# Hymba-style layer on 8 cores: the squares of six of a tile's eight chunks summed on GpSimd instead of by matmul, in the down and out-projections

## The chip, the cores and the metric

One Trainium2 chip, all 8 of its cores. Each core takes one of the 8 prompts of 2048 tokens and 64 of the 512 sample tokens, so 2112 tokens a core, and runs the same program without talking to the others. The metric is the device time in microseconds of the slowest core; lower is better. Comparisons are made in percent of that time.

## The reference, cut to what matters

One layer, with four RMS norms. The change concerns how the mean of squares of three of them is computed.

```python
def rmsnorm(x, g):
    xf = x.astype(jnp.float32)
    r = lax.rsqrt(jnp.mean(xf * xf, axis=-1, keepdims=True) + RMS_EPS)
    return (xf * r).astype(x.dtype) * g

x = x + 1/2 * SwiGLU_1(rmsnorm(x, ffn1_norm))          # norm 0
h = rmsnorm(x, mix_norm)                               # norm 1
x = x + concat(attention(h), s5(h)) @ w_out
x = x + 1/2 * SwiGLU_2(rmsnorm(x, ffn2_norm))          # norm 2
y = rmsnorm(x, final_norm)                             # norm 3
```

The model width is 1024, the inner width of a SwiGLU is 2816.

## The kernel before, in words

The activations stand transposed: the 1024 features are 8 chunks of 128 partitions, the tokens run along the free axis. `xT_s` holds x in float32. The tokens are cut into five tiles of 512, 512, 384, 384 and 320; tiles 0 and 1 are half 0, with its normalised input in `hA_s`, and tiles 2, 3 and 4 are half 1, in `hB_s`. Both buffers are bfloat16, one row of tokens for each chunk.

**The stages.** A SwiGLU of one half is `ffn` (f, half). It has two passes h = 0 and 1, each over 11 of the 22 inner blocks: first gate and up matmuls (stage g), then the down-projection (stage d): for each output chunk c of 128 features and each tile, 11 matmuls accumulate in PSUM and VectorE adds the result to `xT_s` (`down_group`). The order of the program is: `ffn` of norm 0 on half 0; `ffn` of norm 0 on half 1, with the in-projection, attention and SSM of half 0 laid between its groups (`mixed(0)`); `ffn` of norm 2 on half 0, with the same work of half 1 laid between (`mixed(1)`); and `ffn` of norm 2 on half 1. The last stage of each `mixed`, stage d of pass 1, carries `mix_tail`: the GLU of the SSM, for half 1 also the attention of the sample tokens, then the out-projection, in which 8 matmuls a chunk and tile accumulate and VectorE adds to `xT_s`.

**The squares.** As soon as a chunk of a tile has its last value in one of these projections, ScalarE writes its square in bfloat16 to that chunk's row of `hA_s` or `hB_s` (`square`; it is written one group late, through the list `pend`). `norm_fin` then adds up the eight rows over features with eight matmuls against a matrix `ones_s` of 1/1024, ScalarE takes Ln and Exp(-0.5 ...) of the sum into `rt_s`, and VectorE multiplies x by it and by the gain, chunk by chunk (line 227, `hA_s<-xT_s,norms_s,rt_s`).

**What sets the order.** Each engine runs its own list in the order in which the Python program wrote it, and an instruction that waits holds up all behind it. Weights come by DMAs that convert float32 to bfloat16. They are issued by GpSimd, from the same list: `wf` is a ring of three buffers for the SwiGLU weights, `wm_s` one of two for `wout`. A ring buffer is loaded again as soon as the matmuls that read it are done (`release`). In `mixed(1)` the first two `wout` chunks use the ring, whose buffers until then hold the GLU weights; chunks 2 and 3 go to rows of `hB_s`.

Line 217 is every matmul, 221 every ScalarE instruction, 224 every elementwise operation of two tensors, 227 VectorE's scalar-and-tensor form, 83 every DMA.

Of the kernel before, what the change touches and what calls it, by code (L numbers as in the profile page):

```python
# [6 lines left out]
F32 = mybir.dt.float32  # L7
BF16 = mybir.dt.bfloat16
I32 = mybir.dt.int32
AF = mybir.ActivationFunctionType  # L10
ALU = mybir.AluOpType
# [3 lines left out]
KC = 8  # L15
# [6 lines left out]
TT = [(0, 512), (512, 512), (1024, 384), (1408, 384), (1792, 320)]  # L22
BLK_TILE = [0, 0, 0, 0, 1, 1, 1, 1, 2, 2, 2, 3, 3, 3, 4, 4, 4]
HALF = [[0, 1], [2, 3, 4]]
HBASE = [0, 1024]
HLEN = [1024, 1088]
HN = 256
NOWN = 5
EPS = 1e-6
NEG = -30000.0  # L30
TWO_PI = 2.0 * np.pi
# [165 lines left out]
class Builder:  # L197
# [78 lines left out]
    def alloc(self):  # L276
# [58 lines left out]
        self.a3 = self.aT[:, :].rearrange("p (j t) -> p j t", j=NJH)  # L335
        self.fring = Ring(P, "wfd", [w[:, :] for w in self.wf])
        self.mring = Ring(P, "wmd", [self.wm[:, 0:1024], self.wm[:, 1024:2048]])
        self.tok_x, self.tok_h, self.tok_sq = {}, {}, {}
        self.tok_q, self.tok_k, self.tok_v, self.tok_u, self.tok_y = {}, {}, {}, {}, {}
        self.tok_att = {}  # L340
        self.out_toks = []
# [199 lines left out]
    def square(self, kc, ti, eng='act', o=0, n=None):  # L541
# [7 lines left out]
            t = self.tt(h, x, x, ALU.mult, waits=w)  # L549
        self.tok_sq[(kc, ti)] = t  # L550

    def norm_fin(self, gi, ti, bank, final=False, o=0, n=None):

        n = TT[ti][1] if n is None else n
        ms = self.ps[bank]
        for kc in range(KC):
            t_mm = self.mm(ms[:, :n], self.ones[:], self.hs(kc, ti)[:, o:o + n], kc == 0, kc == KC - 1,
                           waits=[self.tok_sq[(kc, ti)], self.t_const] + (self.psr[bank] if kc == 0 else []),
                           signal=(kc == KC - 1))
        rb = (ti + (o > 0)) % 2  # L560
        rt = self.rt[rb]
        t_s = self.act(rt[:, :n], ms[:, :n], AF.Ln, waits=[t_mm, self.t_const] + self.rt_rd[rb], bias=self.epst[:, 0:1], scale=1.0)
        self.psr[bank] = [t_s]
        t_r = self.act(rt[:, :n], rt[:, :n], AF.Exp, waits=[t_s], scale=-0.5)
        yield None
        for kc in range(KC):
            x = self.xs(kc, ti)[:, o:o + n]
            dst = x if final else self.hs(kc, ti)[:, o:o + n]
            t = self.stt(dst, x, self.norms[:, gi, kc:kc + 1], rt[:, :n], ALU.mult, ALU.mult,
                         waits=[t_r, self.t_norms, self.tok_x[(kc, ti)]])  # L570
            if final:
                self.tok_x[(kc, ti)] = t
            else:
                self.tok_h[(kc, ti)] = t
            self.rt_rd[rb] = [t]
            yield 0.15 + 0.6 * n / 512.0
# [27 lines left out]
    def ffn(self, f, half, pre=None, last=False):  # L604
        tiles = HALF[half]
        cnt = 0
        for h in range(2):
# [16 lines left out]
            for idx, grp in enumerate(order):  # L624
# [5 lines left out]
                n = TT[ti][1]  # L630
# [10 lines left out]
                for u, kc in steps:  # L641
                    for i, s in enumerate(bk):
                        b = (0, 2, 1, 3, 4, 5)[2 * s + u]
                        wt = [wts[grp[i][0]][1]] + self.psr[b] if kc == 0 else []
                        t = self.mm(self.ps[b][:, :n], w4[i][:, u, kc, :], self.hs(kc, ti), kc == 0, kc == KC - 1,
                                    waits=wt + [self.tok_h[(kc, ti)]], signal=(kc == KC - 1))
# [30 lines left out]
            for c in range(KC):  # L677
                wv, t_w, wi = self.feed.take()
                wv = wv[:, 0:NJH * 128]
                wv3 = wv.rearrange("p (j n) -> p j n", j=NJH)  # L680
                for ti in tiles:
                    t_y = self.down_group(c, ti, wv3, t_w, tok_a, cnt % nb)
                    cnt += 1
                    for a in pend:
                        self.square(*a)
                    pend = [(c, ti)] if h == 1 else []
                    yield 'd', h, NJH * TT[ti][1] / 2400.0 + 0.03
                self.feed.release(wi, t_y)
            for a in pend:
                self.square(*a)  # L690
            self.aT_rd = t_y

    def down_group(self, c, ti, wv3, t_w, tok_a, b, o=0, n=None):
# [498 lines left out]
    def mix_tail(self, half):  # L1192
# [75 lines left out]
        for c in range(KC):  # L1268
            wv, t_w, wi = wchunk[c]
            wv3 = wv.rearrange("p (k n) -> p k n", k=8)  # L1270
            for ti in tiles:
                l0, n = TT[ti][0] - HBASE[half], TT[ti][1]
                b = 4 + cnt % 4
                cnt += 1
                bl = [k for k in range(17) if BLK_TILE[k] == ti]
                for i in range(8):
                    rhs = self.q[:, i, l0:l0 + n] if i < 4 else self.yS[i - 4][:, l0:l0 + n]
                    wt = []
                    if i == 0:
                        wt = [t_w] + self.psr[b] + [self.tok_att[k] for k in bl]  # L1280
                    if i == 4:
                        wt = [tok_s[(k, ti)] for k in range(4)]
                    t_y = self.mm(self.ps[b][:, :n], wv3[:, i, :], rhs, i == 0, i == 7, waits=wt, signal=(i == 7))
                t_x = self.stt(self.xs(c, ti), self.ps[b][:, :n], 0.25, self.xs(c, ti), mult, add, waits=[t_y, self.tok_x[(c, ti)]])
                self.tok_x[(c, ti)] = t_x
                self.psr[b] = [t_x]
                for a in pend:
                    self.square(*a)
                pend = [(c, ti)]
                yield 1.75 * n / 512.0  # L1290
            if wi is not None:
                self.mring.release(wi, t_y)
                if ringed:
                    load_ring(ringed.pop(0))
        for a in pend:
            self.square(*a)
        self.mix_free = t_y
        yield None
        gens = []
# [466 lines left out]
```

How the kernel before makes its waits and increments, by code:

```python
    def replay(self, eng, engine):  # L91
        for fn, ws, tok, inc in self.q[eng]:
            for sem, val in ws:
                engine.wait_ge(sem, val)
            if fn is None:
                continue
            ins = fn(engine)
            if tok is not None:
                ins.then_inc(tok[0], inc)
```

## Time and profile before

| | |
|---|---|
| time, median of 3 runs (lowest to highest) | 1285.89 us (1284.39 to 1286.25) |
| the profiled execution's own time | 1286.74 us |
| its span, on its slowest core, core 0 | 1285.2 us |
| spans of the 8 cores | 1274.6 to 1285.2 us |
| TensorE matmuls busy | 1222.4 us, 95% of the span |
| VectorE busy | 669.7 us, 52% |
| ScalarE busy | 395.6 us, 31% |
| GpSimd busy | 121.6 us, 9%, 212 instructions |
| mean granted clock of TensorE, core 0 | 0.990 of full speed |

TensorE is busy almost throughout, so a matmul taken out can shorten the program, but only where TensorE is not waiting for something soon after. GpSimd has the most room; what it has is mostly DMA issues. The 5% in which TensorE is idle stand in few places: at the start, and around the norms.

### The profile page before, as it was taken

What the parts mean: (1) busy time and instruction counts of PE and PEld (TensorE: products, weight loads), DVE (VectorE), ACT (ScalarE), POOL (GpSimd) and SP (SyncE); (2) the same over time, 40 slices, a digit from 0 to 9 for tenths busy, and PEclk for the clock granted to TensorE, in tenths of its full rate; (3) what the DMA queues carried; (4) which work ended last, traced back from release to release, by engine and by line L of the source; (5) the groups of instructions that cost most, each with busy time, mean ns of one, the idle gap of its engine ahead of it and who ended that gap; (6) DMA issues with size and microseconds to landing.
All of it is one profiled execution on the core that took longest, in us unless ns stands there. A gap on an engine that the chain in (4) does not pass through costs nothing.

```text
span 1285.2 us, 21439 instructions; the slowest of 8 cores (1274.6 to 1285.2 us)
## 1 busy us (share of the span) xinstructions
PE 1222.4 (95%) x7709; PEld 663.8 (52%) x7790; DVE 669.7 (52%) x1357; ACT 395.6 (31%) x687; POOL 121.6 (9%) x212
## 2 busy tenths in 40 slices
PE   5999999999999899999899899999998999999997
PEld 1444444445564466655446443344454556666666
DVE  3467755462586358743541286668743453332226
ACT  3435211642224422233342113441243332101123
POOL 2112110110000000010100000000011000110000
PEclk9999999999999999999999999999999999999999
DMA  8778844462443245344452253344345235764443
GB/s 196 141 147 182 163 79 68 73 105 43 91 95 70 35 75 99 70 68 67 69 91 40 60 108 55 69 81 99 65 79 88 50 82 117 138 116 73 67 97 141
DMA packets 46423, 117.35 MB, mean 91 GB/s; under 512 B 7720, under 2 KB 12232, under 8 KB 46032
## 3 DMA queue, kind: packets, MB, share of 16 engines
q0 software_dynamic: 27792, 80.79, 38.9%
q1 hardware_dynamic: 18528, 35.18, 8.8%
q8 instruction: 65, 1.06, 0.3%
q14 instruction: 38, 0.31, 0.1%
HBM read 183.39 MB, written 15.37 MB: 155 GB/s over the span
## 4 chain that ended last, share of the span: by engine, by line
PE 83%; DVE 7%; issue 4%; ACT 4%; DMA 2%; DVEq 0%; SPq 0%; ACTq 0%; POOLq 0%
PE ps L217 74%; PE psy L217 8%; ACT rt_s L221 2%; DVE hA_s L227 1%; ACT L221 1%; DMA xT_s<-xT 1%; DVE xT_s L227 1%; DMA wf<-wgu 1%; DVE hB_s L227 1%; DVE hA_s L224 1%; ACT sg_s L221 1%; DMA wm_s<-wout 1%; DVE hB_s L224 0%; DVE rt_s L224 0%; DVE rt_s L227 0%
## 5 line engine op out<-in xcount | busy, mean ns | idle before, releaser
L217 PE MATMUL ps<-hB_s,wf 128*128 128x384 bf16 (+1 forms) x2112 | 329.1, 317 | 3.1 <-ACT sg_s L221 1.8
L217 PE MATMUL ps<-hA_s,wf 128*128 128x512 bf16 x1339 | 305.4, 386 | 11.8 <-DVE xT_s L227 3.9
L221 ACT ACTIVATE sg_s<-ps 128x512 f32<-128x512 f32 (+3 forms) x286 | 148.9, 535 | 509.0 <-PE ps L217 423.2
L217 PE MATMUL ps<-aT_s,wf 128*128 128x512 bf16 (+4 forms) x1607 | 299.9, 341 | 3.7 <-DVE xT_s L227 2.1
L224 DVE TENSOR_TENSOR aT_s<-ps,sg_s 128x512 bf16<-128x512 f32 (+2 forms) x220 | 130.5, 596 | 297.4 <-PE ps L217 247.6
L217 PEld LDWEIGHTS ps<-hB_s,wf 128*128 128x128 bf16 x2112 | 205.9, 98 | 123.3 <-issue 6.3
L217 PEld LDWEIGHTS ps<-aT_s,wf 128*128 128x128 bf16 x1628 | 154.4, 98 | 141.7 <-issue 16.8
L217 PEld LDWEIGHTS ps<-hA_s,wf 128*128 128x128 bf16 x1376 | 135.3, 99 | 176.6 <-issue 24.3
L227 DVE SCALAR_TENSOR_TENSOR xT_s<-ps,xT_s 128x384 f32<-128x384 f32 (+4 forms) x188 | 108.0, 577 | 173.2 <-PE ps L217 172.7
L83 POOL DMA_DIRECT2D wf<-wgu x87 | 46.4, 533 | 661.5 <-PE ps L217 634.4
L221 ACT ACTIVATE hB_s<-xT_s 128x384 bf16<-128x384 f32 (+3 forms) x104 | 47.4, 476 | 82.3 <-DVE xT_s L227 82.3
L221 ACT ACT_TABLE_LOAD x38 | 48.8, 1283 | 61.0 <-PE ps L217 32.2
L83 POOL DMA_DIRECT2D wf<-wd x59 | 31.3, 531 | 360.0 <-PE ps L217 337.3
L221 ACT ACTIVATE hA_s<-xT_s 128x512 bf16<-128x512 f32 x56 | 34.9, 626 | 67.6 <-DVE xT_s L227 47.4
L221 ACT ACTIVATE rt_s<-rt_s 128x512 f32<-128x512 f32 (+5 forms) x64 | 41.2, 643 | 36.2 <-DVE rt_s L227 24.2
L224 DVE TENSOR_TENSOR mix_s<-mix_s 128x256 f32<-128x256 f32 (+1 forms) x111 | 42.4, 382 | 11.2 <-ACT mix_s L221 1.6
L224 DVE TENSOR_TENSOR hA_s<-hA_s 128x256 f32<-128x256 f32 (+2 forms) x92 | 44.9, 515 | 4.9 <-DVE hA_s L224 0.5
L224 DVE TENSOR_TENSOR hB_s<-hB_s 128x256 f32<-128x256 f32 (+2 forms) x94 | 44.6, 512 | 3.5
L227 DVE SCALAR_TENSOR_TENSOR hB_s<-xT_s,norms_s,rt_s 128x384 bf16<-128x384 f32 (+1 forms) x72 | 37.2, 588 | 5.4 <-ACT rt_s L221 5.4
L217 PE MATMUL ps<-mix_s,wm_s 128*128 128x384 bf16 (+2 forms) x165 | 33.2, 353 | 3.4 <-DMA wm_s<-wout 3.2
L227 DVE SCALAR_TENSOR_TENSOR hA_s<-xT_s,norms_s,rt_s 128x512 bf16<-128x512 f32 x48 | 32.7, 746 | 6.6 <-ACT rt_s L221 6.6
L217 PE MATMUL psy<-mix_s,wm_s 128*128 128x512 bf16 (+2 forms) x149 | 29.6, 342 | 0.2
(177 smaller groups left out, 831.3 us busy)
## 6 DMA issues: line engine op xcount, KB each, us to landing
wf<-wgu POOLq DMA_DIRECT2D x87, 512.0 KB, 6.1
wf<-wd POOLq DMA_DIRECT2D x59, 352.0 KB, 4.9
scr_tab<-hB_s SPq DMA_DIRECT2D x8, 512.0 KB, 7.4
hA_s<-scr_tab SPq DMA_DIRECT2D x16, 256.0 KB, 4.4
hB_s<-scr_tab SPq DMA_DIRECT2D x16, 256.0 KB, 3.8
yT<-xT_s SPq DMA_DIRECT2D x8, 512.0 KB, 4.4
xT_s<-xT SPq DMA_DIRECT2D x4, 768.0 KB, 6.5
aT_s<-win POOLq DMA_DIRECT2D x12, 256.0 KB, 14.2
```

Source lines behind the costliest of these rows:

```text
L83: self.q[eng].append((lambda e: e.dma_start(out=out, in_=in_), ws, tok, 16))
L217: return self.P.op('pe', lambda e: e.matmul(out, lhsT, rhs, start=start, stop=stop, skip_group_check=skip), waits=waits, signal=signal)
L221: return self.P.op('act', lambda e: e.activation(out=out, in_=in_, func=func, **kw), waits=waits)
L224: return self.P.op(eng, lambda e: e.tensor_tensor(out=out, in0=in0, in1=in1, op=op), waits=waits)
L227: return self.P.op('dve', lambda e: e.scalar_tensor_tensor(out=out, in0=in0, scalar=scalar, in1=in1, op0=op0, op1=op1), waits=waits)
```

## The change

In the three places that called `square` after a projection (twice in `ffn`, and in `mix_tail`), `square_sum` is called. For chunks 6 and 7 it does what was done before. For chunks 0 to 5 ScalarE writes the square in float32, with a tile's n tokens as two pieces of n/2 that fill two chunk rows of the bfloat16 buffer; from chunk 1 on GpSimd adds it to a running sum in rows 0 and 1, and the fifth addition writes bfloat16 to row 2. Squares alternate between rows 2, 3 and rows 4, 5, so a square waits for the addition before the last. `norm_fin` sums rows 6, 7 and then 2: three matmuls for eight. Norm 0, and the last tiles of norm 3 (`down_last`), stay as they were. That is 12 tiles: 0 and 1 for norms 1, 2 and 3, and 2, 3 and 4 for norms 1 and 2.

```diff
+NSUM = 6
...
+    def square_sum(self, kc, ti):
+        if kc >= NSUM:
+            self.square(kc, ti)
+            return
+        hf = 0 if ti < 2 else 1
+        t0, n = TT[ti]
+        l0 = (t0 - HBASE[hf]) // 2
+        f = self.hf[hf].bitcast(F32).rearrange("p (k t) -> p k t", k=KC)
+        row = lambda k: f[:, k:k + 2, l0:l0 + n // 2]
+        two = lambda ap: ap.rearrange("p (a t) -> p a t", a=2)
+        dst = row(0) if kc == 0 else row(2 + 2 * (kc % 2))
+        t = self.act(dst, two(self.xs(kc, ti)), AF.Square,
+                     waits=[self.tok_x[(kc, ti)]] + self.h_free[hf] + ([self.tok_add[(kc - 2, ti)]] if kc > 2 else []))
+        if kc > 0:
+            out = two(self.hs(2, ti)) if kc == NSUM - 1 else row(0)
+            t = self.tt(out, row(0), dst, ALU.add, waits=[t, self.tok_add[(kc - 1, ti)]], eng='pool')
+        self.tok_add[(kc, ti)] = t
...
     def norm_fin(self, gi, ti, bank, final=False, o=0, n=None):
...
-        for kc in range(KC):
-            t_mm = self.mm(ms[:, :n], self.ones[:], self.hs(kc, ti)[:, o:o + n], kc == 0, kc == KC - 1,
-                           waits=[self.tok_sq[(kc, ti)], self.t_const] + (self.psr[bank] if kc == 0 else []),
-                           signal=(kc == KC - 1))
+        rows = [(kc, self.tok_sq.get((kc, ti))) for kc in range(KC)]
+        if (NSUM - 1, ti) in self.tok_add:
+            rows = rows[NSUM:] + [(2, self.tok_add.pop((NSUM - 1, ti)))]
+        for i, (kc, t_q) in enumerate(rows):
+            t_mm = self.mm(ms[:, :n], self.ones[:], self.hs(kc, ti)[:, o:o + n], i == 0, i == len(rows) - 1,
+                           waits=[t_q, self.t_const] + (self.psr[bank] if i == 0 else []), signal=(i == len(rows) - 1))
...
                     for a in pend:
-                        self.square(*a)
+                        self.square_sum(*a)
```

The additions enter GpSimd's list between the DMA issues. In the kernel before, GpSimd's list in stage d of pass 1 of `mixed(1)`, from the loads for the sample attention on (`hB_s<-cKT`, `hB_s<-cV` are its cached keys and values, `wf<-wd` down weights, `wout` out-projection weights), reads:

```order
L83 DMA hB_s<-cKT 128x2048
L83 DMA hB_s<-cV 128x2048
L83 DMA wf<-wd 128x1408 x4
L83 DMA wm_s<-wout 128x1024 x2
L83 DMA hB_s<-wout 128x1024 x2
L83 DMA wm_s<-wout 128x1024
L83 DMA wf<-wd 128x1408
```

In the changed kernel the same stretch reads:

```order
L84 DMA hB_s<-cV 128x2048
L84 DMA wf<-wd 128x1408
L225 TENSOR_TENSOR hA_s<-hA_s 128x2x256
L84 DMA wf<-wd 128x1408
L225 TENSOR_TENSOR hA_s<-hA_s 128x2x256 x2
L84 DMA wf<-wd 128x1408
L225 TENSOR_TENSOR hA_s<-hA_s 128x2x256 x2
L84 DMA wf<-wd 128x1408
L225 TENSOR_TENSOR hA_s<-hA_s 128x2x256 x2
L84 DMA wm_s<-wout 128x1024 x2
L84 DMA hB_s<-wout 128x1024 x2
L84 DMA wm_s<-wout 128x1024
```

Seven additions of tiles 0 and 1 (chunk 1 of both to chunk 3 of both, and chunk 4 of tile 0) now stand ahead of the first loads of `wout`; the last two stand between them and the `wf<-wd` before.

On TensorE nothing moves; only counts fall. At the end of the same stage and the start of the next `ffn`, where the norms of tiles 2, 3 and 4 (`psy<-hB_s,ones_s`) and of tile 0 for the output (`psy<-hA_s,ones_s`) stand, the list before reads:

```order
L217 MATMUL psy<-mix_s,wm_s 128x320 x8
L217 MATMUL psy<-hB_s,ones_s 128x384 x16
L217 MATMUL psy<-hB_s,ones_s 128x320 x8
L217 MATMUL ps<-hB_s,wf 128x384 x32
L217 MATMUL psy<-hA_s,ones_s 128x512 x8
```

and in the changed kernel:

```order
L218 MATMUL psy<-mix_s,wm_s 128x320 x8
L218 MATMUL psy<-hB_s,ones_s 128x384 x6
L218 MATMUL psy<-hB_s,ones_s 128x320 x3
L218 MATMUL ps<-hB_s,wf 128x384 x32
L218 MATMUL psy<-hA_s,ones_s 128x512 x3
```

Five matmuls of each tile are gone, and the rest stand where they stood.

## Rows read from the trace of the kernel before

**Rows 1.** Timeline of TensorE, first in-projection (start us, us busy, engine line op names count, [idle before <-releaser])

```profile
275.85 1.02 PE L217 MATMUL ps<-hA_s,wm_s 128*128 128x512 bf16 x4
...
279.59 1.18 PE L217 MATMUL ps<-hA_s,wm_s 128*128 128x512 bf16 x3 [0.75 <-DVE hA_s L227]
```

**Rows 2.** Timelines of VectorE and of ScalarE, same place

```profile
261.71 8.01 DVE L227 SCALAR_TENSOR_TENSOR hB_s<-xT_s,norms_s,rt_s 128x384 bf16<-128x384 f32 x16
...
269.80 1.28 ACT L221 ACT_TABLE_LOAD   x1 [0.77 <-DVE hB_s L227]
```

**Rows 3.** Busy by stretch (us each, busy (x count) per engine, granted clock, DMA)

```profile
280.50:283.90 3.40, 3.18 (x12) 1.45 (x12) 0.00 (x0) 0.63 (x2) 0.00 (x0) 0.59 0.11 19
626.40:639.70 13.30, 8.99 (x57) 5.38 (x55) 13.30 (x22) 3.27 (x7) 5.04 (x10) 0.95 0.36 60
...
974.00:976.00 2.00, 2.00 (x8) 0.97 (x7) 0.56 (x1) 0.05 (x1) 0.00 (x0) 0.50 0.17 31
```

**Rows 4.** The same stretch as the first of rows 3, on core 3

```profile
280.50:283.90 3.40, 3.40 (x24) 2.08 (x23) 0.00 (x0) 1.15 (x3) 0.00 (x0) 1.00 0.00 0
```

**Rows 5.** Timeline of TensorE, norm 2 of tiles 0 and 1

```profile
620.88 3.62 PE L217 MATMUL psy<-hA_s,ones_s 128*128 128x512 bf16 x16
...
639.89 8.98 PE L217 MATMUL ps<-hA_s,wf 128*128 128x512 bf16 x29 [2.01 <-DVE xT_s L227]
```

**Rows 6.** Timeline of ScalarE, same place

```profile
626.76 0.87 ACT L221 ACTIVATE hB_s<-xT_s 128x320 bf16<-128x320 f32 x2
```

**Rows 7.** VectorE and GpSimd beside each other in the setup of `ffn` (0, 0)

```profile
100.02 0.42 DVE L224 TENSOR_TENSOR mix_s<-mix_s 128x256 f32<-128x256 f32 x1
...
101.38 1.74 DVE L224 TENSOR_TENSOR mix_s<-mix_s 128x256 f32<-128x256 f32 x1
...
101.77 1.05 POOL L224 TENSOR_TENSOR hB_s<-hB_s,phi_s 128x512 int32<-128x512 int32 x1
```

**Rows 8.** Timelines of TensorE and ScalarE, second in-projection

```profile
648.71 2.76 PE L217 MATMUL psy<-hB_s,ones_s 128*128 128x384 bf16 x16
...
656.44 0.97 PE L217 MATMUL ps<-hB_s,wm_s 128*128 128x384 bf16 x5 [0.42 <-ACT sg_s L221]
...
654.30 1.28 ACT L221 ACT_TABLE_LOAD   x1
```

**Rows 9.** Timeline of TensorE, norm 2 of half 1 and after

```profile
1021.91 1.25 PE L217 MATMUL psy<-hB_s,ones_s 128*128 128x320 bf16 x8 [1.12 <-ACT rt_s L221]
...
1035.43 3.63 PE L217 MATMUL ps<-hB_s,wf 128*128 128x384 bf16 x24 [1.12 <-DVE aT_s L224]
```

**Rows 10.** Timelines of ScalarE and VectorE, same place

```profile
1019.89 1.28 ACT L221 ACT_TABLE_LOAD   x1
...
1022.56 12.26 DVE L227 SCALAR_TENSOR_TENSOR hB_s<-xT_s,norms_s,rt_s 128x384 bf16<-128x384 f32 x24 [3.77 <-ACT rt_s L221]
```

**Rows 11.** Timeline of TensorE, norm 3 of tile 1

```profile
1077.94 1.67 PE L217 MATMUL psy<-hA_s,ones_s 128*128 128x512 bf16 x7
1079.45 31.89 PE L217 MATMUL ps<-hB_s,wf 128*128 128x320 bf16 x208
```

**Rows 12.** Timelines of TensorE, ScalarE and GpSimd, first loads of `wout` in `mixed(1)`

```profile
964.48 4.91 PE L217 MATMUL ps<-aT_s,wf 128*128 128x512 bf16 x21
972.61 4.44 PE L217 MATMUL ps<-mix_s,wm_s 128*128 128x384 bf16 x16 [3.22 <-DMA wm_s<-wout]
...
967.91 0.63 ACT L221 ACTIVATE hA_s<-xT_s 128x512 bf16<-128x512 f32 x1 [1.17 <-DVE xT_s L227]
...
965.19 1.05 POOL L83 DMA_DIRECT2D wm_s<-wout  x2 [1.65 <-PE psy L217]
```

**Rows 13.** The same place on core 2: GpSimd, then TensorE

```profile
961.41 1.06 POOL L83 DMA_DIRECT2D wm_s<-wout  x2 [1.64 <-PE psy L217]
...
965.70 2.76 PE L217 MATMUL ps<-mix_s,wm_s 128*128 128x384 bf16 x16
```

**Rows 14.** Span and mean granted clock of core 3

```profile
core 3: 1283.5 us, clock 0.990
```

More of the change, by code:

```diff
@@ L337, in alloc @@
         self.mring = Ring(P, "wmd", [self.wm[:, 0:1024], self.wm[:, 1024:2048]])
-        self.tok_x, self.tok_h, self.tok_sq = {}, {}, {}
+        self.tok_x, self.tok_h, self.tok_sq, self.tok_add = {}, {}, {}, {}
         self.tok_q, self.tok_k, self.tok_v, self.tok_u, self.tok_y = {}, {}, {}, {}, {}
@@ L689, in ffn @@
             for a in pend:
-                self.square(*a)
+                self.square_sum(*a)
             self.aT_rd = t_y
@@ L1287, in mix_tail @@
                 for a in pend:
-                    self.square(*a)
+                    self.square_sum(*a)
                 pend = [(c, ti)]
@@ L1295, in mix_tail @@
         for a in pend:
-            self.square(*a)
+            self.square_sum(*a)
         self.mix_free = t_y
```

## The prediction

> **What bounds the kernel now.** The table of engines first: TensorE is busy 95% of the span, so the sixty matmuls that go are on the busiest engine. What they are worth is read place by place, so I took the TensorE timeline around each norm next, and for every wait there the timeline of the engine that ends it. The reader is to see three kinds of place. After norm 1 of half 0 TensorE waits for VectorE, several times in a row, the last time 0.75 us [rows 1]. In norm 3 of tile 1 it runs on for 31.89 us without a gap [rows 11]. And in `mixed(1)` it stands 3.22 us for the first `wout` chunk, whose load GpSimd issues [rows 12]. Then come the rows by stretch for the granted clock, and last the other cores, since the metric is the slowest of eight.
>
> **What is removed, place by place.** One 512-column matmul of a norm costs 1.51 / 7 = 0.216 us from start to start [rows 11]; 384 and 320 columns by the same rate 0.162 and 0.135. Five go per tile: 6 x 5 x 0.216 + 4 x 5 x 0.162 + 2 x 5 x 0.135 = 11.1 us of TensorE work. A gain is only what no later wait takes back.
>
> *A, norm 1 of tiles 0 and 1: 2.16 us of work, gain 0.* The first in-projection matmuls start at 275.85 and are held by `hA_s` chunks until 279.59 [rows 1]. Those chunks follow a ScalarE table load at 269.80 that waited for VectorE, which was in 8.01 us of `hB_s` work since 261.71 [rows 2], before any of the removed matmuls. So TensorE comes 2.16 us sooner and waits 2.16 us longer.
>
> *B, norm 2 of tiles 0 and 1: gain 1.5.* The pair takes 16 matmuls at 620.88 [rows 5], ten go. VectorE then has no gap from 626.40 to 639.70 [rows 3], and TensorE waits for the end of that, to 639.89 [rows 5]. Its block begins when TensorE ends the group behind the norms, so it moves 2.16 forward; the Ln and Exp of tile 0 move only 5 x 0.216 = 1.08, but they have that much room. Against it stands one addition, of chunk 5 of tile 4. Its square is in the pair at 626.76, behind the Exp of both tiles [rows 6], so the addition falls into VectorE's block. The rows of GpSimd and VectorE side by side show what that does: an operation of 0.42 us with two SBUF inputs took 1.74 when a GpSimd operation of 1.05 us ran beside it (101.38 + 1.74 is 0.3 us after 101.77 + 1.05) [rows 7]. Priced by length, 320 of 512 columns of 1.05, this is 0.7. I take 2.16 - 0.7 = 1.5, between 2.2 (falls into a gap) and 1.1 (a whole 1.05).
>
> The Trainium skill (SBUF — State Buffer, the rules on the shared port pair) says that a VectorE instruction with two SBUF inputs and a GpSimd instruction that reads SBUF exclude each other for their whole length. By that rule, the trace agrees: 1.74 for 0.42. The same rule says that VectorE's additions from PSUM into `xT_s`, with one SBUF input, are left alone; no row of this trace shows one beside a GpSimd addition.
>
> *C, norm 1 of half 1: 2.3 us of work, gain 0.* The 16 matmuls at 648.71 and the 8 for tile 4 go down to 6 and 3, but the in-projection waits at 656.44 for ScalarE's Silu, which comes after a table load at 654.30 in an unbroken ScalarE chain [rows 8].
>
> *D, norm 2 of half 1 and norm 3 of tile 0: 3.4 us of work, gain 0.* ScalarE starts its table load at 1019.89 without idle time before it, VectorE then has 12.26 us of `hB_s` work from 1022.56 [rows 10], and TensorE waits for what follows that until 1035.43 [rows 9].
>
> *E, norm 3 of tile 1: gain 1.08*, five matmuls in a stretch without waits [rows 11].
>
> **What is added.** Sixty GpSimd additions, near 1.05 us for 512 elements by the nearest row, int32 products [rows 7], so some 50 us on an engine that is 9% busy. The squares stay on ScalarE in number and length. What counts is the order: an addition waits for a square, and GpSimd's DMA issues wait behind it. In `ffn` (0, 0), and in `mixed(0)`, the buffers have 4 us and more between landing and use, and a delay of 1 to 3.5 us is hidden; if that cover went, each would cost its excess, and I keep 0 to 0.5 for all of them.
>
> *F, the first `wout` loads of `mixed(1)`: loss 2.9.* Before, they are issued at 965.19, as soon as the GLU matmuls are done [rows 12]. Now seven additions stand ahead, and the last waits for the square of chunk 4, tile 0. That is the ScalarE row at 967.91, ended at 968.54 [rows 12]; its own addition takes 1.05, so the issue comes at 969.6, 4.4 us later. TensorE ends its last group before the out-projection at 964.48 + 4.91 = 969.39 [rows 12] and has nothing else in its list. From issue to first use took 972.61 - 965.19 = 7.4 us on core 0 [rows 12] and at most 965.70 - 961.41 = 4.3 on core 2, where TensorE did not wait [rows 13]. So the new wait is 0.2 + 4.3 = 4.5 at the least and 0.2 + 7.4 = 7.6 at the most, and up to 0.9 more if VectorE's products with two SBUF inputs hold the additions up: 4.5 to 8.5, against 3.2 now. I take 6.1, near the middle since two core rows give the ends and nothing places it nearer to one: +2.9 (from +1.3 to +5.3).
>
> *The clock.* After the 3.2 us wait, sixteen 384-column matmuls took 4.44 us on core 0 [rows 12] and 2.76 on core 2, which had not waited [rows 13]; the granted clock was 0.50 in 974 to 976 [rows 3], the 1.2 GHz level. That is 1.7 us a time. On core 0 a wait of 6 us may keep it low up to twice as long: +0.8 at F (0 to 1.7). At C the added idle time of 2.3 us may bring a drop where there is none: +0.9 (0 or 1.7). At A core 0 had one already, 0.59 in 280.5 to 283.9 [rows 3], after waits that left core 3 at 1.00 [rows 4]; so I take 0 for core 0 (0 to 1.7), and 1.7 for core 3, whose waits grow by 2.16. At D the room up to 1035.43 takes it.
>
> The Trainium skill (TensorE: Matmul & The Clock Gate, the part on the clock gate) says that an idle TensorE falls to 1.2 GHz and that activity brings back 2.4. It speaks against this change: idle time put in place of filler is not free. The rows agree at F; without the rule the sum would be 1.7 lower.
>
> **Sum on core 0:** A 0, B -1.5, C +0.9, D 0, E -1.1, F +2.9, clock at F +0.8: +2.0. Core 3, 1283.5 long [rows 14], gains its own drop at A and comes up level, and the slowest of several level cores lies higher than one of them: +0.8. The profiled execution of 1286.74 (span 1285.2 and 1.5 around it) becomes 1289.5. That execution lay 0.85 above the median of the runs, so the median goes to **1288.7**. Ends: -2.2 - 1.1 + 1.3 = -2.0 gives 1283.9; 1.7 - 1.1 + 1.7 + 0.5 - 1.1 + 5.3 + 1.7 + 0.8 = +9.5 gives 1295.4.
>
> **Rivals.** *1. The removal counts in full (faster, 1285.9 - 11.1 = 1274.8).* One mechanism: TensorE is the bound at all norms, and the chunks it waits for come earlier by as much as the matmuls. For it: 95% busy. Against it: ScalarE and VectorE start their parts at A and D at times that no removed matmul sets [rows 2, 10]. It decides where the table load at 269.80 would have waited for TensorE. Chance 0.03.
>
> *2. The load at F is hidden (faster).* Only B and E count: -2.6 to -3.2, 1283.0. It decides from the point where the seventh addition ends before 965.2, that is, if the square of chunk 4 came 4.4 us sooner. Against it: that square waits for a down group which TensorE itself runs after the GLU matmuls [rows 12]. Or the loads land in less than 4.3. Chance 0.08.
>
> *3. F bites at its short end and no further drop comes (no change).* -1.5 - 1.1 + 1.3 to +2.0, about 1285. For it: core 2's landing [rows 13], and the issue now finds the `wf` load done. Against: on the slow cores the landing was the longest. Chance 0.33.
>
> *4. Long landing and drops in all places (slower still).* F at +5 and three drops: 1294. For it: the long wait on core 0. Chance 0.11. That the additions take twice 1.05 adds 1 us at F and belongs here.
>
> **How the numbers follow.** My forecast, slower by about 3 us, has 0.45. What a measurement of this kernel can tell from no change is 0.2%, 2.6 us: faster is below 1283.3, slower above 1288.5. Faster: rivals 1 and 2 without the latter's edge, 0.10. Same: rival 3, the edge of 2, and a fifth of the forecast's own spread below 1288.5, less what of rival 3 lies above: 0.39. Slower: 0.51. The range 1283.5 to 1293.5 leaves out rival 1, half of 2, and the upper half of 4, and holds the forecast's own of 1286 to 1292.
>
> **What would show it.** In the profile after: no wait but the longer one at A (2.2 us more between 273.7 and 279.6); the wait for `wm_s<-wout` at 4.5 to 8.5 us on all cores, with GpSimd's issue right behind an addition and about 4.4 us after the GLU matmuls; a VectorE operation near 1.4 us instead of 0.7 in the block of B; clocks of 0.5 after A, C and F on cores that had none. If that `wout` wait stays near 3 us, F is wrong and the time falls to 1283. If TensorE's start at 279.6 moves forward, A is wrong.

## The result, and the profile after

| | before | changed |
|---|---|---|
| median of 21 runs each, on one chip | 1285.45 us | 1291.36 us |
| the profiled execution's own time | 1286.74 us | 1289.04 us |
| span of the slowest core | 1285.2 us | 1287.3 us (core 6) |
| TensorE busy | 1222.4 us | 1218.6 us |
| GpSimd busy, instructions | 121.6 us, 212 | 189.4 us, 272 |

The ratio of the times is 1.0033, with a 95% interval from 1.0021 to 1.0044: slower by about 4.3 us, where 3 were forecast. It leaves out the executions in which some cores ran at a much lower clock, 3 of 21 before and 9 of 21 changed, which the medians of the table contain, so their difference of 5.9 us is not the effect of the change. The busy shares and the largest new groups, from the page of the changed kernel (its slowest core, 6); the last two rows end with the idle time ahead of the group:

```profile
PE 1218.6 (95%) x7730; PEld 658.4 (51%) x7730; DVE 678.0 (53%) x1357; ACT 395.3 (31%) x687; POOL 189.4 (15%) x272
...
L225 POOL TENSOR_TENSOR hA_s<-hA_s 128x512 f32<-128x512 f32 (+1 forms) x30 | 39.0, 1303 | 42.3 <-ACT hA_s L222 42.1
L218 PE MATMUL ps<-mix_s,wm_s 128*128 128x384 bf16 (+2 forms) x168 | 33.6, 352 | 7.2 <-DMA wm_s<-wout 7.1
```

An addition of 512 float32 takes 1.30 us in the mean (1.26 at the shortest, up to 1.58), and one wait for `wout` costs 7.1 us. TensorE has sixty matmuls less, but its busy time fell by 3.8 us, not 11.1 (on another core, it is true): those that are left run more at the lower clock, whose mean over the span is 0.986 on core 6 where core 0 of before had 0.990. (This is line 218 for every matmul; each line number of before is one higher now.)

**Where the time went, by stretch.** I cut TensorE's timeline on each core where the norm matmuls start (`ones_s`) and where the GLU of `mixed(1)` starts, and took the mean of the eight cores. The matmuls between two marks are the same in both kernels but for those removed. Microseconds:

```
                                          before   after   change
start to norm 1 of tiles 0, 1             265.90   265.83    -0.1
to norm 2 of tiles 0, 1       (A)         352.29   353.47    +1.2
to norm 1 of half 1           (B)          27.64    25.33    -2.3
to the GLU of mixed(1)        (C)         294.46   294.51     0.0
to norm 2 of half 1           (F)          72.03    78.81    +6.8
to norm 3 of tile 1           (D)          59.76    59.75     0.0
to the last matmul            (E)         202.00   200.93    -1.1
```

Two stretches gain 3.4 us together, two lose 8.0, and two lie level although matmuls went from them. The mean over cores is 4.6 us longer. The two slowest cores differ by 2.1 only, in part because the wait at F was long just on the slowest cores of the profiled execution of before, and is long on all now.

**F.** GpSimd and then TensorE on core 6 (start us, us busy, engine, line, operation, names, count, and in brackets the idle time before it and what ended it), answering to [rows 12, 13]:

```profile
968.07 2.85 POOL L225 TENSOR_TENSOR hA_s<-hA_s 128x512 f32<-128x512 f32 x2 [4.26 <-ACT hA_s L222]
970.87 1.10 POOL L84 DMA_DIRECT2D wm_s<-wout  x2
...
962.65 1.25 PE L218 MATMUL psy<-mix_s,wm_s 128*128 128x320 bf16 x8
963.74 4.91 PE L218 MATMUL ps<-aT_s,wf 128*128 128x512 bf16 x22
975.78 4.26 PE L218 MATMUL ps<-mix_s,wm_s 128*128 128x384 bf16 x16 [7.13 <-DMA wm_s<-wout]
```

The issue stands right behind an addition, 970.87 - 962.65 = 8.22 us after the start of the last GLU matmuls; on the eight cores this is 8.21 or 8.22, and it was 1.79 or 1.80 before. So it is 6.4 us later, on every core. The wait is 5.90 to 7.71 us, 6.5 in the mean; before it was 0 to 3.22 and 1.35 in the mean.

Why it is 6.4 and not 4.4 stands in the lists of ScalarE and VectorE. On core 6, the kernel before:

```profile
958.25 1.95 DVE L227 SCALAR_TENSOR_TENSOR mix_s<-hB_s,mix_s 128x384 bf16<-128x384 f32 x4
...
960.58 1.28 ACT L221 ACT_TABLE_LOAD   x1 [1.53 <-DVE mix_s L224]
...
963.53 0.64 ACT L221 ACTIVATE hA_s<-xT_s 128x512 bf16<-128x512 f32 x1
965.35 0.63 ACT L221 ACTIVATE hA_s<-xT_s 128x512 bf16<-128x512 f32 x1 [1.17 <-DVE xT_s L227]
```

and the changed kernel, whose places are 1.82 us later in time (962.65 against 960.83 for the last GLU matmuls):

```profile
960.07 4.11 DVE L228 SCALAR_TENSOR_TENSOR mix_s<-hB_s,mix_s 128x384 bf16<-128x384 f32 x4
...
960.44 2.85 POOL L225 TENSOR_TENSOR hA_s<-hA_s 128x512 f32<-128x512 f32 x2 [7.60 <-ACT hA_s L222]
...
964.26 1.28 ACT L222 ACT_TABLE_LOAD   x1 [3.32 <-DVE mix_s L228]
...
967.21 1.16 ACT L222 ACTIVATE hA_s<-xT_s 128x512 f32<-128x512 f32 x2
```

Four GLU products of VectorE, which read two SBUF operands, take 4.11 us in place of 1.95 beside two additions (960.44 + 2.85). ScalarE's table load waits for them, 3.32 for 1.53, and so the square of tile 1's chunk 3, which stood alone 1.8 us ahead of the last, now comes straight before it. Two additions of 1.4 us are left behind the squares where I had counted one of 1.05. In numbers: the last square ends 967.21 + 1.16 - 962.65 = 5.72 us after the start of the last GLU matmuls, and ended 965.35 + 0.63 - 960.83 = 5.15 after it before; from its end to the issue it is now 2.5 us. Of the 2.0 us by which the issue is later than forecast, 0.6 are the later square and 1.4 the additions.

**The clock at F.** Granted clock on core 6 (per stretch: its length, busy us and count of TensorE, weight loads, VectorE, ScalarE and GpSimd, then clock, DMA share, GB/s):

```profile
974.00:976.00 2.00, 0.22 (x1) 0.14 (x2) 0.00 (x0) 0.00 (x0) 0.00 (x0) 0.50 1.10 202
976.00:980.00 4.00, 4.00 (x17) 2.04 (x16) 0.56 (x1) 0.52 (x1) 0.00 (x0) 0.64 0.77 143
980.00:983.00 3.00, 3.00 (x21) 1.84 (x19) 1.51 (x3) 1.51 (x3) 1.06 (x2) 1.00 0.00 0
```

0.50 is the 1.2 GHz level. The sixteen matmuls behind the wait took 4.26 us here, 2.76 on a core that had not waited [rows 13]. Of the 6.8 us of this stretch 5.2 are the wait, and 1.3 of the other 1.6 are these sixteen matmuls, which take 4.63 us in the mean of the cores and took 3.37.

**A.** TensorE on core 6, then on core 3, answering to [rows 1, 4]:

```profile
268.10 1.46 PE L218 MATMUL psy<-hA_s,ones_s 128*128 128x512 bf16 x6
...
276.85 1.02 PE L218 MATMUL ps<-hA_s,wm_s 128*128 128x512 bf16 x4 [2.09 <-ACT sg_s L222]
...
280.58 2.10 PE L218 MATMUL ps<-hA_s,wm_s 128*128 128x512 bf16 x9 [0.75 <-DVE hA_s L228]
```

```profile
263.87 1.46 PE L218 MATMUL psy<-hA_s,ones_s 128*128 128x512 bf16 x6
...
272.62 1.10 PE L218 MATMUL ps<-hA_s,wm_s 128*128 128x512 bf16 x4 [2.10 <-ACT sg_s L222]
...
276.36 4.00 PE L218 MATMUL ps<-hA_s,wm_s 128*128 128x512 bf16 x9 [0.54 <-DVE hA_s L228]
```

The 2.16 us taken out come back as a wait of 2.09 to 2.3 us on every core. On four cores of eight (1, 3, 4 and 7) the nine matmuls behind it take about 4.00 us in place of 2.10. On core 1 the granted clock there is 0.50:

```profile
281.00:285.00 4.00, 4.00 (x10) 1.52 (x11) 0.00 (x0) 0.60 (x1) 0.00 (x0) 0.50 0.06 10
```

**B and E.** TensorE and VectorE on core 6, answering to [rows 3, 5, 11]:

```profile
620.46 1.46 PE L218 MATMUL psy<-hA_s,ones_s 128*128 128x512 bf16 x6
...
637.91 2.72 PE L218 MATMUL ps<-hA_s,wf 128*128 128x512 bf16 x6 [2.01 <-DVE xT_s L228]
...
623.81 0.56 DVE L228 SCALAR_TENSOR_TENSOR xT_s<-ps,xT_s 128x384 f32<-128x384 f32 x1 [2.59 <-PE ps L218]
624.29 3.33 DVE L228 SCALAR_TENSOR_TENSOR hA_s<-xT_s,norms_s,rt_s 128x512 bf16<-128x512 f32 x4
...
1080.97 0.81 PE L218 MATMUL psy<-hA_s,ones_s 128*128 128x512 bf16 x3
```

From the first norm matmul to the end of VectorE's block it is now 637.91 - 620.46 = 17.45 us, and was 639.89 - 620.88 = 19.01 [rows 5]: 1.56 less. The first four `hA_s` products take 3.33, 0.6 more than the 2.73 that this row has without an addition beside it. Behind the block the next 29 matmuls up to the norm take less too, 7.87 us in the mean of the cores (7.74 to 8.06) where they took 8.64 (7.76 to 9.11). That is the clock: after the same wait of 2.01 us the granted clock over them was 0.70 on core 0 before, and is 0.80 on core 6 now. At E five matmuls are gone, and 1.07 us with them.

**C and D.** At both TensorE waits longer than before, and starts again no sooner:

```profile
645.65 1.14 PE L218 MATMUL psy<-hB_s,ones_s 128*128 128x384 bf16 x6
...
653.38 0.97 PE L218 MATMUL ps<-hB_s,wm_s 128*128 128x384 bf16 x5 [2.73 <-ACT sg_s L222]
...
655.99 4.62 PE L218 MATMUL ps<-hA_s,wf 128*128 128x512 bf16 x16
...
1025.16 0.57 PE L218 MATMUL psy<-hB_s,ones_s 128*128 128x320 bf16 x3 [2.33 <-ACT rt_s L222]
1026.58 7.04 PE L218 MATMUL ps<-hB_s,wf 128*128 128x384 bf16 x32 [0.85 <-DVE hB_s L228]
...
1038.68 3.63 PE L218 MATMUL ps<-hB_s,wf 128*128 128x384 bf16 x24 [0.52 <-DVE aT_s L225]
```

Sixteen 512-column matmuls take 4.62 us after C, 3.62 where the clock is full; on this core the granted clock was

```profile
656.00:661.00 5.00, 5.00 (x21) 2.19 (x20) 0.00 (x0) 4.19 (x6) 0.00 (x0) 0.80 0.26 51
```

and 1.00 over the same matmuls before. So 10 to 20 us behind the mark, and counted from it, every core of the changed kernel lies 1.1 to 1.3 us later than its own trace of before, and from 20 to 80 us 0.5 to 0.7 later. Further on single cores lie from 2.9 us earlier to 2.2 later, and at the GLU the eight come to 0.0 in the mean (-1.2 to +2.2). At D 32 matmuls take 7.04 against 5.36, and the wait for `aT_s` falls from 1.12 [rows 9] to 0.52: the room there takes the clock too.

### The profile page after: what moved, and what is told of

Its sections match the earlier page's. It is cut to its first block, busy times and chain, and to the rows that moved or that the text cites. A ratio compares the mean times of both kernels' runs of the same rounds, so it can differ in the third digit from the quotient of the medians.

```text
span 1287.3 us, 21585 instructions; the slowest of 8 cores (1280.5 to 1287.3 us)
## 1 busy us (share of the span) xinstructions
PE 1218.6 (95%) x7730; PEld 658.4 (51%) x7730; DVE 678.0 (53%) x1357; ACT 395.3 (31%) x687; POOL 189.4 (15%) x272
## 3 DMA queue, kind: packets, MB, share of 16 engines
q8 instruction: 64, 1.05, 0.3%
## 4 chain that ended last, share of the span: by engine, by line
PE 81%; DVE 8%; issue 4%; ACT 4%; DMA 2%; DVEq 0%; SPq 0%; ACTq 0%; POOL 0%; POOLq 0%
PE ps L218 73%; PE psy L218 8%; ACT L222 2%; DMA xT_s<-xT 2%; ACT rt_s L222 1%; DVE hA_s L228 1%; DVE hB_s L228 1%; DVE xT_s L228 1%; DVE hA_s L225 1%; DVE mix_s L225 1%; ACT sg_s L222 1%; DMA wf<-wgu 1%; DVE hB_s L225 0%; DVE rt_s L225 0%; DVE mix_s L228 0%
## 5 line engine op out<-in xcount | busy, mean ns | idle before, releaser
L218 PE MATMUL ps<-hA_s,wf 128*128 128x512 bf16 x1376 | 310.6, 386 | 8.2 <-DVE xT_s L228 3.3
L222 ACT ACTIVATE hB_s<-xT_s 128x384 bf16<-128x384 f32 (+5 forms) x104 | 47.5, 476 | 85.2 <-DVE xT_s L228 85.2
L222 ACT ACTIVATE hA_s<-xT_s 128x512 f32<-128x512 f32 (+1 forms) x56 | 34.6, 626 | 68.2 <-DVE xT_s L228 41.6
L225 POOL TENSOR_TENSOR hA_s<-hA_s 128x512 f32<-128x512 f32 (+1 forms) x30 | 39.0, 1303 | 42.3 <-ACT hA_s L222 42.1
```

What stands on the lines that cost most here:

```text
L218: return self.P.op('pe', lambda e: e.matmul(out, lhsT, rhs, start=start, stop=stop, skip_group_check=skip), waits=waits, signal=signal)
L222: return self.P.op('act', lambda e: e.activation(out=out, in_=in_, func=func, **kw), waits=waits)
L225: return self.P.op(eng, lambda e: e.tensor_tensor(out=out, in0=in0, in1=in1, op=op), waits=waits)
```

## The experiments

Each was timed against the kernel before, and the ratio with its 95% interval is what counts. The line "by stretch" gives the mean of the eight cores of one profiled execution, as in the table above; the stretches not named are as before within 0.5 us, but for the first, up to norm 1, which lies from 0.95 us shorter (e2) to 0.93 longer (e5). Nothing that e2 changes lies in it, and nothing that e7 changes lies in F, which is 1.0 us shorter there: a difference of up to 1 us in one stretch can be chance.

**e1, the `wout` loads ahead of the additions.** The additions are all there; only GpSimd's list is turned at one place.

```diff
         for c in ringed[:2]:
             load_ring(c)
+        if half == 1:
+            q = P.q['pool']
+            q[-4:] = q[-2:] + q[-4:-2]
```

> As the changed kernel, but in mixed(1) the first two wout loads stand ahead of the last two additions in GpSimd's list. Theory (the late wout loads make the loss): TensorE's wait for wm_s at the start of the out-projection, 5.9 to 7.7 us on the eight cores of the changed kernel, falls to 0 to 4, as before the change (0 to 3.2); ratio to the kernel before 0.998 to 1.000. Rival 1 (the loss is clock drops where idle time took the place of the removed matmuls, at norm 1, norm 2 and norm 3): those stay, ratio 1.002 or more. Rival 2 (the additions slow VectorE through the shared port, so the GLU of mixed(1), and with it the moment wm_s comes free, is about 2 us late whatever the order): the wait falls by only half, ratio about 1.0015.

Measured: 1284.11 us against 1284.15, ratio 1.0003 [0.9992, 1.0013]. By stretch: A +1.1, B -2.3, C -0.9, F +1.9, E -1.1. GpSimd and TensorE on core 6:

```profile
961.38 0.57 POOL L84 DMA_DIRECT2D wf<-wd  x1
962.59 1.05 POOL L84 DMA_DIRECT2D wm_s<-wout  x2 [0.65 <-PE psy L218]
966.20 2.86 POOL L225 TENSOR_TENSOR hA_s<-hA_s 128x512 f32<-128x512 f32 x2 [2.55 <-ACT hA_s L222]
...
960.79 1.25 PE L218 MATMUL psy<-mix_s,wm_s 128*128 128x320 bf16 x8
...
968.77 4.15 PE L218 MATMUL ps<-mix_s,wm_s 128*128 128x384 bf16 x16 [1.98 <-DMA wm_s<-wout]
```

The issue is again 1.80 us after the GLU matmuls, and the wait 1.8 to 3.1 us on the eight cores (mean 2.3). The whole loss is gone, at the edge of what the theory gave. Rival 1, clock drops as the main cost, falls, since they are all still there. Rival 2 is wrong in its mechanism: the products still take 4.11 us (`mix_s<-hB_s,mix_s`), yet `wm_s` comes free on time, as the last GLU matmuls do not wait for them. Its number at F was near, though: 1.9 us are left of 6.8. Three parts of them show, 1.6 together: the wait is 0.9 longer in the mean, the sixteen matmuls behind it take 0.4 more, and a later `wout` chunk, issued behind more additions, is waited for on two cores (1.39 us on core 6, 0.93 on core 1). The longer wait is in the landing, from issue to first use 6.0 to 7.3 us, 6.5 in the mean, where before it was 5.6. The load ahead, `wf<-wd`, still stands behind two additions: it is issued 1.0 us later than before against the GLU matmuls, and so only 1.2 us ahead of `wout` in place of 2.2. That this is the reason no run isolates; in all kernels the landing is the longer, the closer the load ahead (see the last section).

**e2, the cut alone.** The kernel before with three norm matmuls for eight and no addition; five chunks are missing from each sum.

```diff
-        for kc in range(KC):
+        rows = list(range(KC)) if gi == 0 or (gi == 3 and ti > 1) else [6, 7, 2]
+        for i, kc in enumerate(rows):
...
```

> The kernel before with three norm matmuls for eight in the same twelve tiles and no additions: five chunks' squares are left out of the sum, so its output differs. Theory: norm 2 of tiles 0 and 1 gives 2.2 us, norm 3 of tile 1 gives 1.1, the removed matmuls of norm 1 and of norm 2 of half 1 give 0 and up to 2 us of clock drops; ratio 0.997 to 0.999 (2 to 4 us). Rival 1 (clock drops give it all back): 1.000 or more. Rival 3 (removed matmuls count in full, 11.1 us): 0.9915.

Measured: 1280.81 us against 1284.15, ratio 0.9986 [0.9974, 0.9998]. By stretch: A +0.8, B -2.5, C +0.3, F -0.7, D 0, E -1.1, together 3.2 us less. So all sixty together, at no cost on another engine, are worth 1.8 us by the ratio and 3.2 by the stretches, of 11.1, as expected. Rival 1 (1.000 or more) lies just outside the interval. Rival 3, the removal in full, is excluded.

**e3, the additions alone.** All sixty additions, and eight norm matmuls again (the row with the sum six times).

```diff
-            rows = rows[NSUM:] + [(2, self.tok_add.pop((NSUM - 1, ti)))]
+            rows = rows[NSUM:] + [(2, self.tok_add.pop((NSUM - 1, ti)))] * 6
```

> The changed kernel with all additions, but eight norm matmuls again: the row that holds the sum is added six times, so its output differs and TensorE has the work of before. Theory (the additions cost by the late loads and the port): wait at the start of the out-projection of mixed(1) 5 to 8 us, ratio 1.005 to 1.007 (6 to 9 us, the difference after minus cut-only). Rival 1 (the loss comes from removed filler and its clock drops): 1.000 to 1.002.

Measured: 1291.83 us against 1284.15, ratio 1.0066 [1.0054, 1.0079]. By stretch: A +0.5, B +0.2, F +6.9. TensorE on core 6 waits at the same place:

```profile
975.46 4.00 PE L218 MATMUL ps<-mix_s,wm_s 128*128 128x384 bf16 x12 [8.05 <-DMA wm_s<-wout]
```

The loss is made by the additions and lies in the one stretch F; that norm matmuls are missing in front of waits, where they filled TensorE's time, is not needed for it. Cut and additions apart come to -0.14 and +0.66%, +0.52% together, and both at once to +0.33%; the intervals are each 0.25% wide, so the two parts may or may not just add up.

**e4, norms 1 and 2 alone.** The squares of tiles 0 and 1 for norm 3 by matmul, as before.

```diff
-        if kc >= NSUM:
+        if kc >= NSUM or (self.f_now == 1 and ti < 2):
```

> The changed kernel, but the squares of tiles 0 and 1 after the last down-projection (norm 3) are summed by matmul as before; norms 1 and 2 stay changed. Theory: no addition stands ahead of the wout loads of mixed(1), so the wait for wm_s is 0 to 3.2 us as before; norm 3 of tile 1 gives up its 1.08 us; what is left is norm 2's 1.5 and clock drops at norm 1 and norm 2 of 0 to 2: ratio 0.998 to 1.0005. Rival 1: those drops are most of the loss, 1.002 or more.

Measured: 1284.13 us against 1284.15, ratio 0.9998 [0.9986, 1.0010]. By stretch: A +1.9, B -2.3, C -1.4, F -0.4. With no addition ahead of the loads the wait is 0 to 2.9 us. So the ten additions for norm 3 of tiles 0 and 1 (gain at E 1.1), seven of which stand ahead of `wout`, carry the loss; with e1 it is their place in the list. What A gives back here, seven cores of eight with the long form of A, is most of what B gains.

**e7, the cut at norm 1 of tiles 0 and 1 alone**, no additions; five chunks are missing from this sum.

```diff
+        rows = [6, 7, 2] if gi == 1 and ti < 2 else list(range(KC))
```

> The kernel before with three matmuls for eight in norm 1 of tiles 0 and 1 alone and no additions: five chunks' squares are left out of this sum, so its output differs. 2.16 us of TensorE work go. Theory: none of it shortens the program, and idle time in its place leaves TensorE at half clock for a stretch on some or all cores; from the start of these matmuls to norm 2 the mean of the cores goes from 352.3 us to 353 to 354.5; ratio 1.000 to 1.002. Rival 1 (the prediction's own term: no gain, no clock loss on the level of the whole): 352.3, ratio 1.000. Rival 2 (the work counts): 350.1, ratio 0.9983.

Measured: 1285.86 us against 1285.33, ratio 1.0009 [1.0000, 1.0018]. By stretch: A +1.4 (353.71), all else within 1.0. The expectation holds, and rival 2 (0.9983) is excluded. TensorE on core 0, and its clock there:

```profile
267.76 1.46 PE L217 MATMUL psy<-hA_s,ones_s 128*128 128x512 bf16 x6
...
276.51 1.02 PE L217 MATMUL ps<-hA_s,wm_s 128*128 128x512 bf16 x4 [2.09 <-ACT sg_s L221]
...
280.25 4.00 PE L217 MATMUL ps<-hA_s,wm_s 128*128 128x512 bf16 x9 [0.54 <-DVE hA_s L227]
```

```profile
280.00:284.00 4.00, 3.75 (x9) 1.39 (x10) 0.10 (x1) 0.60 (x1) 0.00 (x0) 0.50 0.30 56
```

Ten matmuls less, and the program is no shorter; if anything longer. Stretch A has a short form (351.6 to 352.4 us) and a long one (353.6 to 355.0), in which these nine matmuls take 3.4 to 4.0 us in place of 2.10, on every one of its 36 cores. Over all runs here, the long form came on 25 of 40 cores where norm 1 was cut (after, e1, e2, e4, e7), and on 11 of 40 where it was not (before, e3, e5, e6, e8): 4 to 7 of 8 in each kernel of the first kind, 1 to 3 of 8 in each of the second. The means are 353.57 and 352.61. So the cut makes a clock drop likelier, and costs 1.0 us in the mean. Cores with the same waits have it or not; what decides on one core these traces do not show.

**e8, the late issue alone.** The kernel before, with the first two `wout` loads of `mixed(1)` held until the square of chunk 4 of tile 0. No addition.

```diff
         for c in ringed[:2]:
-            load_ring(c)
+            load_ring(c, [self.tok_sq[(4, 0)]] if half == 1 else [])
```

> The kernel before, but the first two wout loads of mixed(1) also wait for the square of chunk 4 of tile 0; no addition on GpSimd, and no port is shared. The issue is then some 3.3 us later. Theory (the late issue is the cost): TensorE's wait for wm_s rises from 1.35 us (mean of the cores) to 4 to 5.5, the granted clock after it is low for longer; ratio 1.002 to 1.004. Rival (the cost is VectorE slowed by the shared port, or memory traffic, and not the issue): wait under 2.5, ratio 1.000 to 1.001.

Measured: 1288.37 us against 1285.33, ratio 1.0031 [1.0019, 1.0043]. By stretch: F +4.1. GpSimd and TensorE on core 5:

```profile
966.72 1.05 POOL L83 DMA_DIRECT2D wm_s<-wout  x2 [5.54 <-ACT hA_s L221]
...
961.04 1.25 PE L217 MATMUL psy<-mix_s,wm_s 128*128 128x320 bf16 x8
962.12 4.91 PE L217 MATMUL ps<-aT_s,wf 128*128 128x512 bf16 x22
972.33 4.00 PE L217 MATMUL ps<-mix_s,wm_s 128*128 128x384 bf16 x12 [5.29 <-DMA wm_s<-wout]
```

The issue comes 5.68 us after the last GLU matmuls in place of 1.80, 3.9 later; the wait is 3.5 to 5.3 (mean 4.0), 2.7 longer than before. With no port shared and no addition, the late issue alone costs 4.1 us in its stretch and about as much on the whole, and the rival (a wait under 2.5 us, ratio up to 1.001) is excluded. It also splits F: of the 6.4 us by which the changed kernel issues late, 3.9 come with a wait for the square alone, and the other 2.5 with the two additions and what delays them.

**e6, norm 2 of tiles 0 and 1 alone** (ten additions), and **e5, this with norm 3 of tile 1** (fifteen), where the two `wout` loads go ahead of the addition that would stand right before them. This is that of chunk 3; the expectation says chunk 4, and counts three additions that stay ahead where the trace has two. `SUMMED` holds the stage and the tile; e6 has the first two entries and not the last three lines:

```diff
+    SUMMED = [((0, 1), 0), ((0, 1), 1), ((1, 0), 1)]
...
-        if kc >= NSUM:
+        if kc >= NSUM or (self.f_now, ti) not in self.SUMMED:
...
+        if half == 1:
+            q = P.q['pool']
+            q[-3:] = q[-2:] + q[-3:-2]
```

> Additions only for norm 2 of tiles 0 and 1 (10 of the 60). Theory: from the start of this norm's matmuls to those of norm 1 of half 1 the program is 2.3 us shorter, as in the other kernels with this part, and nothing else moves; ratio 0.998 to 0.9985. Rival (it is given back at the next wait, in mixed(1)): 0.9995 to 1.0005.

> Additions only where the removed matmuls stand before a long stretch: norm 2 of tiles 0 and 1 and norm 3 of tile 1 (15 additions, not 60), and the first two wout loads of mixed(1) ahead of the addition of chunk 4. Theory: norm 2 gives 2.3 us, norm 3 of tile 1 gives 1.1, the wait for wm_s stays at 0 to 3.2, norm 1 is left alone and so is its clock; ratio to the kernel before 0.997 to 0.998 (2.5 to 3.5 us faster). Rival (three additions left ahead of the loads still slow VectorE's GLU products and make wm_s free later): 0.999 to 1.000.

Measured: e6 1282.80 us, ratio 0.9979 [0.9966, 0.9992]; e5 1282.00 us, ratio 0.9970 [0.9960, 0.9980], both against 1285.33. By stretch, e6: A +0.4, B -2.8, C -0.3, F -0.5, E +0.3; e5: A +0.2, B -2.5, C -0.4, F -1.0, E -1.1. In e5, core 3, which waits longest at F, has the wait that before had too:

```profile
969.87 4.44 PE L218 MATMUL ps<-mix_s,wm_s 128*128 128x384 bf16 x16 [2.24 <-DMA wm_s<-wout]
```

e5 lies at the faster end of what was expected, and e6 just beyond it (0.9979 for 0.998 to 0.9985, within the interval). e6's rival is excluded, and so is e5's: its GLU products take 3.03 us in place of 1.95 beside one addition each, and the wait is no longer for it (0 to 2.2). e5 is faster than both kernels of this study: by 3.3 to 3.9 us than before, and so by some 0.6% than the changed one, a comparison by way of the kernel before, in two measurements. Its fifteen additions gave 0.30%, and sixty norm matmuls' worth cut without any cost gave 0.14% in e2 (0.9986 [0.9974, 0.9998]); the intervals overlap a little, so that the few give more than the many is likely, and not shown.

## Why the prediction was right, and where its terms were off

It said slower by 3 us, because the first `wout` loads of `mixed(1)` go behind the additions. The result is slower by 4.3, and e1, e4 and e8 show that cause: take it away and the loss is gone, put a late issue alone (3.9 us of the 6.4) into the kernel before and 0.31% is lost. That the size came out so near is in part luck: the misses of single terms were larger than that of the sum, and went both ways. Term by term, with the mean of the cores:

- **A, gain 0: right**, and the wait grew by as much as went. What was under-rated is the clock. I gave it 0 on core 0 and 1.7 on core 3, and it came to +1.2 in the mean (1.0 over all the kernels with this cut); e7 isolates it. Core 0 lost its own drop, and core 3 got one. The releaser was another than I named: ScalarE's Silu, behind the table load, holds the PSUM buffer of the first in-projection group, ahead of the `hA_s` chunks. The gain was 0 by either.
- **B, 1.5: right by its own measure** (1.56 to the end of VectorE's block, with 0.6 for the addition beside the products, 0.7 forecast). Up to the next norm it is more, 2.3 in the mean: from the end of the block to that norm core 6 now takes 645.65 - 637.91 = 7.74 us, and core 0 of before took 648.71 - 639.89 = 8.82 [rows 5, 8] for the same matmuls, with less time at the lower clock. I had not counted on that, and why the drop is shorter now was not tested.
- **C, gain 0, clock +0.9:** the drop came on all eight cores, about 1.0 us each, as the 4.62 for 3.62 shows. It lies inside stretch C, which all the same comes out level at 0.0. Half of it is back 20 us behind the mark; what gives back the other half, or whether it is only lost in the scatter of single cores, was not traced.
- **D, gain 0: right.** The drop there, 1.7 us on core 6, is hidden as the text said.
- **E, 1.08: right,** 1.07.
- **F, +2.9 and 0.8 for the clock: mis-sized,** on two counts. The issue came 6.4 us later, not 4.4. The step that failed is "its own addition takes 1.05": two additions of 1.4 stand behind the last squares. One part is the length, 1.3 (1.4 here) and not 1.05. The other is that I weighed the port only as holding the additions up; it holds up VectorE's products, whose delay goes through ScalarE's table load to the square. Landing was kinder, 3.7 to 5.5 us from issue to use, 4.3 in the mean, where my 6.1 holds 5.9 for it; so the wait of 6.5 lies near the 6.1 that I took because two misses, 2.0 and 1.6 us, nearly cancel. The second count is the base: I subtracted core 0's 3.22, and the mean core had 1.35. Against the mean the term is +5.2 for the wait and +1.6 for the clock.
- **The slowest of eight, +0.8:** it was worked out from nothing but that several cores would be level, and no run measures it by itself. In the profiled executions the slowest core rose by 2.1 us and the mean core by 4.6. Against the mean the forecast's terms were 3.1 too low at F and 1.2 at A, and 0.8 too high at B, 0.9 at C and 0.8 here: that leaves the sum 1.8 below 4.6.

Rival 1 (11.1 us in full) is excluded by e2. Rival 2 (the load is hidden) is what e1 makes true by order, and even then the time is level with before, not 1283.0, because by the stretches A (+1.1) and what is left at F (+1.9) take most of what B and E give (-3.4); C (-0.9) and the first stretch (-0.5), which nothing here explains, leave the sum of that one execution 1.8 below. Rival 3 had the landing right (4.3 in the mean, as on core 2 before) and the issue wrong. Rival 4 had 5 us at F, which is what the mean core got.

## What to carry to other kernels

A matmul off the busiest engine is worth its time only where nothing waits soon after: of sixty, ten at norm 2 and five at norm 3 paid, and the rest turned into waits, with a lower clock at some. Work moved to an idle engine must be read in that engine's list: what DMA issue is queued behind it, and what does that instruction wait for? Issue loads ahead of additions that wait. And where a wait differs from core to core, look at all of them: here the change put it on every core, and the loss of 4.3 us lay nearer to the rise of the mean core, 4.6, than to the 2.1 between the two slowest.

## What the runs showed of the hardware

- A GpSimd addition of two float32 SBUF operands takes 1.26 to 1.28 us for 512 elements, 1.00 for 384 and 0.86 for 320, and up to 1.58 for 512 beside VectorE products with two SBUF operands, where the int32 products of [rows 7] took 1.05 for 512.
- Beside one such addition four VectorE products with two SBUF operands (384 elements) went from 1.95 us to 3.03, beside two to 4.11: 1.08 us an addition, nearly its own length. VectorE's additions from PSUM into `xT_s`, of which the trace of before had no case beside an addition, keep their length. GpSimd and VectorE of the changed kernel, core 6:

```profile
998.93 1.28 POOL L225 TENSOR_TENSOR hA_s<-hA_s 128x512 bf16<-128x512 f32 x1
...
999.42 0.69 DVE L228 SCALAR_TENSOR_TENSOR xT_s<-ps,xT_s 128x512 f32<-128x512 f32 x1 [1.88 <-PE ps L218]
```

It is the 0.69 us that this operation takes with GpSimd idle. The Trainium skill (SBUF — State Buffer, "Who interferes with whom") says that a VectorE instruction with two SBUF inputs contends with a GpSimd instruction that reads SBUF, and that one with at most one SBUF input, outside the two-port modes, does not. By that rule, both kinds of row agree: 1.95 to 3.03 us, and 0.69 unchanged.
- The clock drop after a wait is not certain: with the same waits at A, some cores ran the next nine matmuls in 2.10 us and others in 4.00. With 2 us more of waiting ahead it came on 25 of 40 cores instead of 11 of 40. It has to be priced as a chance times about 2 us, and over eight cores some get it.
- From issue to first use the two `wout` loads took 3.7 to 7.4 us in all these runs (an upper bound where TensorE did not wait). It goes with how long ahead of them the load before, `wf<-wd`, was issued:

| ahead by | kernels | issue to use, range | mean |
|---|---|---|---|
| 1.2 us | e1 | 6.0 to 7.3 us | 6.5 us |
| 2.2 us | before, e2, e4 to e7 | 4.0 to 7.4 us | 5.0 to 5.6 us |
| 6.1 us | e8 | 3.8 to 5.6 us | 4.4 us |
| 7.6 us | changed, e3 | 3.7 to 5.8 us | 4.3, 4.5 us |

So a late issue costs less than its own delay: 2.7 us of wait for 3.9 in e8, 5.2 for 6.4 in the changed kernel. That the loads wait for the one ahead fits these rows, and no run isolates it.
